# Norm sums on VectorE, three projections by seven products, and selection by transposes in a two-block transformer

### What is the reference?

```python
def rmsnorm(x, g):
    xf = x.astype(jnp.float32)
    y = xf * lax.rsqrt(jnp.mean(xf * xf, axis=-1, keepdims=True) + EPS)
    return (y * g.astype(jnp.float32)).astype(x.dtype)
...
def conv_module(xn, w_in, b_in, dw_w, dw_b, ln_g, ln_b, w_out):
    h = xn @ w_in + b_in
    a, gate = jnp.split(h, 2, axis=-1)
    h = a * jax.nn.sigmoid(gate)
    h = lax.conv_general_dilated(
        h, dw_w[:, None, :], window_strides=(1,), padding=[(CONV_WIDTH - 1, 0)],
        dimension_numbers=('NWC', 'WIO', 'NWC'), feature_group_count=D_CONV) + dw_b
    h = jax.nn.silu(layernorm(h, ln_g, ln_b))
    return h @ w_out

def cross_attn(hn, memn, wq, wk, wv, q_gain, k_gain, wo):
    ...
    o = jnp.einsum('bhtm,bmhd->bthd', p, v).reshape(bsz, t_len, D_MODEL)
    return o @ wo

def second_block(...):
    h = x
    for l in range(DEPTH_2):
        xn = rmsnorm(h, norm_mix[l])
        h = h + (mixer_ab(xn, ...) if l % 2 == 0 else conv_module(xn, ...))
        h = h + cross_attn(rmsnorm(h, norm_cross[l]), rmsnorm(mem, norm_mem[l]), ...)
        h = h + swiglu(rmsnorm(h, norm_ffn[l]), w_gate[l], w_up[l], w_down[l])
    return h
```

### Which lines change?

- The squares of the memory norm and of the layer norm are added over the eight chunks by VectorE, and those of one half of the attention's output norm from four chunks to two, ahead of the product with ones.
- In the convolution's layer norm the scaling of a chunk and its gating follow each other chunk by chunk, where all chunks were scaled first.
- The output projections of both cross attentions (co0, co1) and of the convolution (conv_out) keep their first unit and form units 1 to 3 from seven products of 128 tokens; VectorE forms the block sums and joins the products, and ScalarE copies two of them.
- The experts' selection products with the identity are transposes.
- In the first stage the recurrence's convolution stands ahead of a short series on VectorE.

```diff
+OUTPUTS = ("co0", "conv_out", "co1")
+W_AT, Q_AT, T_AT = {}, {}, {}
+_w = _q = _t = 0
+for _name in ("co0", "ffn0", "conv_out", "co1", "ffn1"):
+    W_AT[_name], Q_AT[_name], T_AT[_name] = _w, _q, _t
+    _w, _q, _t = (_w + 3, _q + 3, _t + 1) if _name in OUTPUTS else (_w + LINKED, _q + JOBS + 4, _t + 4)
+OUT_BANKS = {1: (2, 3), 2: (1, 5), 3: (6, 3)}
...
+        near = [row(un[:, :, :]), std[:, :], rinv[:, :]]
+        out_tx = {s: [reg(a + 512 * i, 4, P) for i in range(4)] for s, a in zip(OUTPUTS, (0, 0, 4096))}
+        out_sets = {s: {1: [reg(a + 512 * i, 512) for i in range(3)], 2: near,
+                        3: [reg(b + 512 * i, 512) for i in range(3)]}
+                    for s, a, b in zip(OUTPUTS, (2048, 6400, 6144), (4096, 2304, 0))}
+        out_part = row(tv[:, :, :])[:, 0:5 * P].rearrange("p (a t) -> p a t", a=5)
...
-            def output_linear(first, rhs, ready=None, fill=None):
-
-                for j in range(4):
-                    stationary(first + j, two(j), rhs, ready if j == 0 else None)
-                    if fill and j == 0:
-                        fill()
+            def products(ws, u, kn, x, sums, regions, names, opens=False, closes=False):
+
+                old = {(k, t): x[:, kn * k:kn * (k + 1), P * t:P * (t + 1)] for k in range(2) for t in range(2)}
+                at = {"A11": 0, "A12": kn, "D": C, "A22": C + kn}
+                use = {1: ("A11", old[0, 0]), 2: ("A12", old[1, 0]), 3: (2, old[1, 1]), 4: ("A22", sums[3]),
+                       5: (0, sums[0]), 6: (1, sums[1]), 7: ("D", sums[2])}
+                for p in names:
+                    a, b = use[p]
+                    for k in range(kn):
+                        lhs = ws[a][:, k * P:(k + 1) * P] if isinstance(a, int) else tile(u, at[a] + k)
+                        mm = pe.matmul(regions[p], lhs, b[:, k, :], start=opens and p == names[0] and k == 0,
+                                       stop=closes and p == names[-1] and k == kn - 1, skip_group_check=True)
+                return mm
+
+            def piece(bank, r):
+
+                return PS[bank][:, r * P:(r + 1) * P]
+
+            def split_regions(x, y):
+
+                at = {p: piece(x, r) for p, r in ((5, 0), (1, 1), (7, 2), (6, 3))}
+                at.update({p: piece(y, r) for p, r in ((2, 0), (3, 1), (4, 2))})
+                return at
+
+            def output_linear(name, rhs, ready, residual_at, fill=None):
+
+                stationary(AT[name], two(0), rhs, ready)
+                if fill:
+                    fill()
+                pe.wait_ge(S["tsum_ready"], T_AT[name] + 1)
+                for j in range(1, 4):
+                    pe.wait_ge(S["wsum_ready"], W_AT[name] + j)
+                    args = out_sets[name][j], AT[name] + j, 4, rhs, out_tx[name], split_regions(*OUT_BANKS[j])
+                    products(*args, (5, 1, 7, 6), opens=True).then_inc(S["quad_mm"], 1)
+                    if j == 3:
+                        pe.wait_ge(S["res_ready"], residual_at + 2)
+                    products(*args, (2, 3, 4), opens=True, closes=True).then_inc(S["units_done"], 1)
...
-            for j in range(4):
-                pe.wait_ge(S["msq_ready"], j + 1)
-                for c in (2 * j, 2 * j + 1):
-                    mm = pe.matmul(PS[7][:, 0:T], tb("ones"), kst[0][:, c, :], start=(c == 0), stop=(c == C - 1))
-            mm.then_inc(S["mstat_mm"], 1)
             stationary(AT["q"], two(2), xn, normed(0))
+            pe.wait_ge(S["msq_ready"], 5)
+            pe.matmul(PS[7][:, 0:T], tb("ones"), kst[0][:, 0, :], start=True, stop=True).then_inc(S["mstat_mm"], 1)
             stationary(AT["q"] + 1, two(3), xn)
...
-                pe.wait_ge(S["osq_ready"], 2 - g)
-                for c in range(4):
-                    mm = pe.matmul(bank[:, 0:T], tb("ones"), sq[:, 4 * g + c, :], start=(c == 0), stop=(c == 3))
+                pe.wait_ge(S["osq_ready"], 3 - 2 * g)
+                for c in range(4 if g else 2):
...
-                    mm = pe.matmul(bank[:, tk * P:(tk + 1) * P], selg[:, tk, :], tb("ident"), start=True,
-                                   stop=True)
+                    mm = pe.transpose(bank[:, tk * P:(tk + 1) * P], selg[:, tk, :], tb("ident"))
...
+            pe.wait_ge(S["lnsq_ready"], 5)
+            pe.matmul(PS[1][:, 0:T], tb("ones"), sq[:, 0, :], start=True, stop=True).then_inc(S["lnsum_mm"], 1)
...
+            def norm_behind(name, n):
+
+                for j in range(4):
+                    if j:
+                        squares(n, j - 1)
+                        act.wait_ge(S["quad_mm"], Q_AT[name] + j)
+                        if j > 1:
+                            act.wait_ge(S["res_ready"], 4 * RES[n] + j)
+                        f(out_part[:, 0:2, :], PS[OUT_BANKS[j][0]][:, 0:2 * P].rearrange("p (a t) -> p a t", a=2),
+                          ACT.Copy).then_inc(S["quad_copied"], 1)
+                squares(n, 3)
+                deviation(n, "eps6")
...
+            def block_sums(u, kn, ws):
+
+                slot = slot_of(u)
+                dve.wait_ge(landed[slot], 16 * loads_of(u))
+
                 def block(t):
                     return ring[:, slot, t * P:(t + kn) * P]
 
                 a11, a12, a21, a22 = block(0), block(kn), block(C), block(C + kn)
-                s1, s2, s4 = (weight_set(i)[:, r, 0:kn * P] for r in range(3))
+                s1, s2, s4 = (w[:, 0:kn * P] for w in ws)
                 mark(tt(s1, a21, a22, ALU.add))
                 link(tt(a21, a21, a11, ALU.subtract))
                 link(tt(s2, s1, a11, ALU.subtract))
...
+            def combine_split(n, x, part, j):
+
+                bank = PS[x]
+                dve.wait_ge(S["quad_copied"], n)
+                p5, p1, mid, last = part[:, 0, :], part[:, 1, :], part[:, 2:4, :], part[:, 4, :]
                 link(tt(last, bank[:, 3 * P:4 * P], p1, ALU.add))
                 pair = bank[:, :].rearrange("p (a r t) -> p a r t", a=2, r=2)[:, :, 0, :]
                 link(tt(mid, pair, over(last, 2), ALU.add))
-                link(tt(last, down_part[:, 3, :], p5, ALU.add))
+                link(tt(last, part[:, 3, :], p5, ALU.add))
                 whole = xT[:, 2 * j:2 * j + 2, :].rearrange("p a t -> p (a t)")
-                mark(tt(whole, whole, down_part[:, 1:5, :].rearrange("p a t -> p (a t)"), ALU.add))
-
-            def finish_down(l, j):
-
-                dve.wait_ge(S["units_done"], AT[f"ffn{l}"] + 2 * NG + 3 * j + 3)
+                mark(tt(whole, whole, part[:, 1:5, :].rearrange("p a t -> p (a t)"), ALU.add))
...
+            def finish_split(u, y, j):
+
+                dve.wait_ge(S["units_done"], u + 1)
                 settle()
                 part = xT[:, 2 * j:2 * j + 2, :].rearrange("p a t -> p (a t)")[:, 0:3 * P]
-                tt(part, PS[2 * j + 1][:, 0:3 * P], part, ALU.add).then_inc(S["res_ready"], 1)
+                tt(part, PS[y][:, 0:3 * P], part, ALU.add).then_inc(S["res_ready"], 1)
...
+            def output_sums(name, j):
+
+                block_sums(AT[name] + j, 4, out_sets[name][j])
+
+            def residual_split(name, n, gain, between):
+
+                for j in range(4):
+                    if j == 0:
+                        dve.wait_ge(S["units_done"], AT[name] + 1)
+                        tt(xT[:, 0:2, :], two(0), xT[:, 0:2, :], ALU.add).then_inc(S["res_ready"], 1)
+                    else:
+                        combine_split(Q_AT[name] + j, OUT_BANKS[j][0], out_part, j)
+                        finish_split(AT[name] + j, OUT_BANKS[j][1], j)
+                    gains(n, j, gain)
+                    add_squares(n, j)
+                    between(j)
...
+            pair = kst[0][:, 0:2, :]
+            dve.wait_ge(S["msq_ready"], 1)
+            for j in range(1, 4):
+                dve.wait_ge(S["msq_ready"], j + 1)
+                link(tt(pair, pair, kst[0][:, 2 * j:2 * j + 2, :], ALU.add))
+            tt(pair[:, 0, :], pair[:, 0, :], pair[:, 1, :], ALU.add).then_inc(S["msq_ready"], 1)
...
+            dve.wait_ge(S["osq_ready"], 2)
+            tt(sq[:, 0:2, :], sq[:, 0:2, :], sq[:, 2:4, :], ALU.add).then_inc(S["osq_ready"], 1)
...
+                    if j < 2:
+                        output_sums(f"co{l}", j + 1)
...
+                dve.wait_ge(S["o_ready"], first + 4)
+                token_sums(co[l], 4, *out_tx[f"co{l}"])
+                output_sums(f"co{l}", 3)
+                residual_split(f"co{l}", cross_norm(l) + 1, f"ffn{l}", first_weights)
...
+            pair = sq[:, 0:2, :]
+            dve.wait_ge(S["lnsq_ready"], 1)
+            for j in range(1, 4):
+                dve.wait_ge(S["lnsq_ready"], j + 1)
+                link(tt(pair, pair, sq[:, 2 * j:2 * j + 2, :], ALU.add))
+            tt(pair[:, 0, :], pair[:, 0, :], pair[:, 1, :], ALU.add).then_inc(S["lnsq_ready"], 1)
+            output_sums("conv_out", 1)
             dve.wait_ge(S["lnstd_ready"], 1)
             link(dve.reciprocal(rinv[:, 0:T], std[:, 0:T]))
```

(121 more changed lines are left out.)

### What does the profiler show before the change?

The page is one execution under the profiler, slowest core; times in us unless marked ns, Lnnn a source line. Parts: engine busy times, 40 slices in busy tenths (PEclk is TensorE's granted clock), DMA queues, the critical chain, the costliest instruction groups (busy, mean ns, idle before and its releaser), DMA issues.

```text
span 2034.6 us, 29517 instructions
## 1 busy us (share of the span) xinstructions
PE 1999.8 (98%) x11192; PEld 1303.7 (64%) x11193; DVE 798.7 (39%) x1705; ACT 420.7 (21%) x817; POOL 22.7 (1%) x56
## 2 busy tenths in 40 slices
PE   9999999999999999999999999999999999999999
PEld 7678333333443344333333587889999886889999
DVE  4643121122121112121122367226766694237774
ACT  4432121122111121121122222231100212221100
POOL 0000000000000000000000020000000000000000
PEclk9999999999999999999999999999999999999999
DMA  8257999999999998999999943424445533324430
GB/s 337 79 206 292 370 422 422 420 421 422 422 397 413 421 421 340 423 422 419 422 422 422 421 151 126 180 90 145 166 169 184 188 124 124 126 102 161 172 125 22
DMA packets 80986, 565.19 MB, mean 278 GB/s; under 512 B 10048, under 2 KB 10720, under 8 KB 13056
## 3 DMA queue, kind: packets, MB, share of 16 engines
q1 hardware_dynamic: 79088, 556.92, 68.6%
q0 software_dynamic: 1808, 6.98, 0.9%
HBM read 559.11 MB, written 4.19 MB: 277 GB/s over the span
## 4 chain that ended last, share of the span: by engine, by line
PE 89%; DMA 7%; ACT 1%; DVE 1%; issue 1%; ACTq 0%; DVEq 0%; SPq 0%
PE bank L565 19%; PE bank L1342 19%; PE bank L995 17%; PE bank L1014 9%; DMA ring<-in_stream 7%; PE bank L946 3%; PE bank L928 3%; PE bank L1038 3%; PE bank L619 3%; PE bank L724 2%; PE bank L980 2%; PE bank L1068 1%; PE bank L937 1%; PE bank L916 1%; PE bank L1284 1%; PE bank L1227 1%
## 5 line engine op out<-in xcount | busy, mean ns | idle before, releaser
L995 PE MATMUL bank<-ring,sq 128*64 128x512 f32 x1904 | 419.2, 595 | 9.1 <-DMA ring<-in_stream 7.8
L995 PEld LDWEIGHTS bank<-ring,sq 128*64 128x64 f32 x1904 | 132.2, 137 | 274.0 <-issue 244.1
L1515 ACT ACTIVATE B<-bank 128x256 f32<-128x256 f32 (+1 forms) x206 | 91.1, 456 | 644.3 <-PE bank L1342 335.4
L1014 PE MATMUL bank<-ring,sq 128*64 128x512 f32 x896 | 198.4, 595 | 0.0
L565 PE MATMUL bank<-xn,ring 128*128 128x256 f32 x864 | 191.6, 382 | 0.3
L565 PEld LDWEIGHTS bank<-xn,ring 128*128 128x128 f32 x864 | 164.5, 191 | 25.8 <-issue 3.6
L2425 DVE TENSOR_TENSOR xg<-bank,mbias 128x512 f32<-128x512 f32 x32 | 22.1, 692 | 373.4 <-PE bank L980 329.0
L1014 PEld LDWEIGHTS bank<-ring,sq 128*64 128x64 f32 x896 | 61.9, 137 | 116.6 <-issue 116.6
L1342 PE MATMUL bank<-B,ring 128*128 128x128 f32 x992 | 131.3, 275 | 0.0
L2405 DVE TENSOR_SCALAR B<-B 128x128 f32<-128x128 f32 x66 | 15.9, 283 | 270.7 <-PE bank L916 270.6
L1342 PEld LDWEIGHTS bank<-B,ring 128*128 128x128 f32 x992 | 120.9, 192 | 0.0
(11 more groups left out here) (407 smaller groups left out, 2332.4 us busy)
## 6 DMA issues: line engine op xcount, KB each, us to landing
ring<-in_stream SPq DMA_DIRECT2D x516, 1024.0 KB, 14.2
B<-in_stream SPq DMA_DIRECT2D x6, 1024.0 KB, 9.3
mem_kv<-ring POOLq DMA_DIRECT2D x2, 1024.0 KB, 7.1
B<-mem_kv POOLq DMA_DIRECT2D x2, 1024.0 KB, 7.0
xT<-in_x SPq DMA_DIRECT2D x1, 1024.0 KB, 5.3
ring<-in_mem SPq DMA_DIRECT2D x1, 1024.0 KB, 10.9
mem_kv<-xg POOLq DMA_DIRECT2D x1, 1024.0 KB, 5.9
prob<-in_stream SPq DMA_DIRECT2D x2, 512.0 KB, 11.3
```

The lines of the kernel that those rows point to most:

```text
L995: mm = pe.matmul(PS[4 + kind][NARROW * h:NARROW * (h + 1), :], xs[:, k % 4, NARROW * (k // 4):NARROW * (k // 4 + 1)], weights(e, j, kk, h) ...
L1014: mm = pe.matmul(PS[6][NARROW * h:NARROW * (h + 1), :], hT[0][:, f % 4, NARROW * (f // 4):NARROW * (f // 4 + 1)], weights(e, j, kk, h), st ...
L1515: return act.activation(out_, in_, fn, **kw)
```

### How long did it take before?

| what | value |
|---|---|
| median of 3 runs | 2035.43 us (2034.67 to 2036.43) |
| the profiled execution | 2036.48 us, span 2034.6 us |
| granted TensorE clock, mean | 0.997 |
| busy: TensorE, VectorE, ScalarE | 1999.8, 798.7, 420.7 us |
| expert stage, 200 to 1146 us: moved by DMA | 381 to 422 GB/s |
| from 1146 us on: moved by DMA | 109 to 171 GB/s |
| transposes of the experts' gates (line 980) | 240 instructions, 39.4 us |

### What happened to the run time?

Faster: a run takes 0.72% less time than it did.

| | before | after |
|---|---|---|
| median | 2035.07 us (2034.67 to 2036.43, 4 runs) | 2021.08 us (2020.01 to 2022.28, 4 runs) |
| profiled execution, its span | 2036.48, 2034.6 us | 2020.01, 2018.2 us |
| granted TensorE clock, mean | 0.997 | 0.997 |
| busy: TensorE, VectorE, ScalarE | 1999.8, 798.7, 420.7 us | 1979.7, 849.5, 421.5 us |

The ratio is 0.9928 (95% interval 0.9915 to 0.9941): the change takes off 14.0 us, by the interval 12.0 to 17.3. The two profiled executions lie further apart, 16.4 us in their spans, since the one of before was slower than all four runs in the table and the one of after was the fastest of its four.

The account below looks back on a forecast made before the run. TensorE was taken to bound the kernel nearly everywhere, with the weight stream also limiting in the expert stage. The terms 3.0 + 1.8 + 2.8 + 1.0 made 8.6 us, so 2026.8 us, range 2019.5 to 2032.

Parts of the forecast that it names:

- the memory norm's alone: Memory norm: one product of 0.43 us replaces eight chunk sums of 3.45 us, on the path, so 3.0 us saved.
- the attention norm: Attention norm: 0.9 us of products saved, but an add of 0.7 us on VectorE, so nothing gained.
- the layer norm: Layer norm: 1.8 of 3.0 us kept, as gated chunks take VectorE 0.83 us each against 0.43 us of matmul.
- The price of 0.112 us an instruction and 0.65 us a unit: Output projections: 56 narrow instructions take 6.26 us a unit for 6.91, 0.65 saved, 5.8 in all over nine units.
- The 3 us of waits: Output projections: new waits of about 2 us in the convolution output and 0.5 at each other, leaving 2.8 of 5.8.
- the slow outcome: All three projections: VectorE's queue holds up TensorE some 3 us for each unit but the first, about 2045 us; slower 0.04.
- the row of 22.8 us: Expert stage: selection products take 22.8 us; one transposing instruction for two saves 0.33 us an expert, 11 in all.
- the 11 us of an unhindered stage: Expert stage: if it kept the 11 us saved on selection, the kernel would be at 2017 us.
- The share kept: Expert stage: narrow experts only wait longer for weights as loads resume the pace; 1 us kept, at the wide experts.

### Why the direction and the range were right, and the size too small

The forecast was 2026.8 us, 8.6 us faster; measured were 14.0 us (12.0 to 17.3), at 2021.08 us, inside the range of 2019.5 to 2032 but near its fast end. Four terms of the sum were too small; the memory norm's alone was met.

The main cause of the outcome is that TensorE's removed work was on the path and nothing came in its place outside the expert stage. TensorE is busy 98% of the span before and after. The sums of squares gave 3.0, 0.9 and 3.0 us and the three output projections with seven products 2.0 us each, 12.8 us by the chains of the two profiles. The expert stage is the one place where removed work was mostly not time: of 8.7 us taken off TensorE (22.6 us of selection products became 13.9 us of transposes) about 2.7 were kept.

- **Sums of squares, right in kind, two of three sizes wrong.** The forecast had 3.0, 0 and 1.8 us. The memory norm is as forecast: 3.45 us became 0.43. For the attention norm the add on VectorE was set against the 0.9 us saved on TensorE as if both stood in one line; the add runs from 150.2 to 150.9 us of the kernel after, while TensorE works on the other half of the projection until 155.9, and the whole 0.87 us (1.73 to 0.86) stayed. For the layer norm the forecast compared the rates, 0.83 us of VectorE a chunk against 0.43 us of TensorE, and not the start. With the sums, the chunk by chunk order and the order of the first stage alone the kernel took 5.5 us less (3.5 to 8.1). There VectorE has the first gated chunk 2.7 us ahead of TensorE, which still works on values for 6.87 us. As three chunks are scaled ahead, the other seven come at 0.68 us each, which uses up 1.7 us of the lead, and TensorE goes on without a wait.
- **Seven products, right for TensorE, the waits wrong.** The price of 0.112 us an instruction and 0.65 us a unit held exactly: three units took 18.76 us where 20.73 stood. The 3 us of waits, 2 of them in the convolution output, did not come. With the seven products alone the kernel took 4.8 us less (2.6 to 6.7), and TensorE's narrow products run in one piece of 18.76 us at each of the three projections. So the slow outcome, 3 us of hold-up for each unit but the first, did not come either; for nine units, beside the other terms of the sum, it would have made some 2051 us, not the 2045 forecast. The forecast counted the operations of VectorE without setting them against the time at which each result is wanted. For the last unit of the convolution output, the sums of the weights end at 1722.3 us in the kernel after, and TensorE begins that unit only at 1723.9; joining costs 1.7 us (0.29, 0.42, 0.29 and 0.69), less than the 2.7 us that TensorE takes for the other three products.
- **Selection, cause right, row wrong, share too small.** The forecast took the row of 22.8 us for the selection. That row is another operation, the turning of picked tokens, which stays at 140 instructions; that it is nearly of the same size was luck. The selection's own products were 128 instructions and 22.6 us, and halving their number did not halve the time: 0.177 us an instruction became 0.217. So TensorE saves 8.7 us, 0.27 for each of 32, and not 11. That the loads take most of this back was right, so the 11 us of an unhindered stage did not come. With transposes as the only change the kernel took 2.1 us less (0.4 to 4.1), and TensorE's waits for loads rose from 7.8 to 12.0 us. With the experts' loads halved, so that no wait for a load is left, the same change gave 8.3 us from the first narrow expert to the last.
- **The share kept, place right, 2.7 us where 1 was counted.** It comes at the wide experts and in the narrow passes behind them, where the ring is full and the loads wait for TensorE; the forecast named the wide experts and sized the share without the rates of the loads. With transposes as the only change, measured from the first narrow expert by the ends of waits for loads, nothing was gained up to the wait ahead of the first wide expert (314.6 us before, 314.7 with them), 1.9 us up to the wait ahead of the second (510.6 and 508.7) and 2.7 us at the stage's end. In the narrow pass behind the first wide expert the loads moved 359 GB/s before and 379 with transposes alone, at the end of the second wide expert 350 and 369, and in most other stretches about 422; by these rates the loads lose 2.6 us less, an estimate that accounts for the 2.7. The stage with products varies by about 1 us (1023.5 to 1024.4 us in three profiles), so the share is known to no better than that.

Of the selection the Trainium skill, page "Perfetto Trace Analysis", section "Transposes", says that a logical transpose is to be a transpose and not a standard matmul; the trace agrees in direction, with 0.353 us for the two instructions of a product and 0.217 for the transpose. The Trainium skill, page "TensorE: Matmul & The Clock Gate", section "Terms", has a transpose mode of trn2 that is four times faster for float32; in this trace a transpose is 1.6 times faster than the product with the identity, by busy time in place, and the measured ratio decides.

The selection, the seven products and the sums, each alone, sum to 12.4 us (2.1, 4.8 and 5.5) against 14.0, within their intervals. The profiles place more, 2.7, 5.9 and 6.9 us, also within the intervals; whether anything takes the difference back is not shown. What the chunk by chunk order of scaling and gating does by itself was not run. Sixteen operations end at the same time in either order, and with all eight scaled first the first gated chunk would have been there at about 1706.5 us, before TensorE comes to it at 1707.2 (an estimate, at 0.40 us an operation), so an effect is not to be expected; that is argued and not shown.

### What carries over to other kernels?

Before taking a wait off a saving, set the time at which the other engine has the result against the time at which it is wanted; a slower rate costs nothing while the lead lasts. Ask of each stage what paces it: the same 0.27 us an expert was worth 8.3 us where TensorE paced the stage and about 2.7 us where loads did. Find the row of the changed line by its line number and its buffers, not by its size.

### What did the runs show of the chip that was not expected?

- A float32 transpose of 128x128 takes 0.217 us of busy time in the place of a product's two instructions at 0.177 each, so one instruction for two saves 38% and not half.
- Narrow float32 products of 128 columns cost 0.112 us against 0.216 us for 256 columns, so seven of eight products save 9.4% of the time (6.26 us for 6.91), not 12.5%.
- Executions of one kernel differ by as much as a single part of this change: the kernel before ran from 2032.48 to 2037.33 us in one set of 15 runs and from 2032.96 to 2039.72 in another. In the profiles without the sums the stage up to the router ended between 182.8 and 184.8 us, with a wait for an early load of 1.4 to 2.4 us.
